# Relative-bias rows computed at the start of the opening, later parameters loaded apart, and the first eight expert numbers written early

### What is the reference?

```python
def first_block(x, ...):
    for i in range(DEPTH):                      # 2
        h = rmsnorm(x, norm_mix[i])
        proj = h @ w_in[i]                      # split: attention, conv, gla
        ...
        x = x + jnp.concatenate([o_da, o_sc, o_g], axis=-1) @ w_out[i]
        x = x + peer(rmsnorm(x, norm_ffn[i]), peer_w_q[i], peer_keys1[i], peer_keys2[i], peer_u[i], peer_v[i])
    return rmsnorm(x, norm_final)

def peer(xn, w_q, keys1, keys2, u, v):
    q = (xt @ w_q).reshape(T, PEER_HEADS, 2, PEER_HALF)
    s1 = jnp.einsum('thd,nd->thn', q[:, :, 0], keys1)
    s2 = jnp.einsum('thd,nd->thn', q[:, :, 1], keys2)
    v1, i1 = lax.top_k(s1, 16); v2, i2 = lax.top_k(s2, 16)
    cand = (v1[..., :, None] + v2[..., None, :]).reshape(T, PEER_HEADS, 256)
    sc, ci = lax.top_k(cand, 16)
    experts = e1 * 128 + e2                     # e1 = i1[ci // 16], e2 = i2[ci % 16]
    ...
    ub = jnp.take(u, eb, axis=0)                # 128 rows of 1024 per token
    hb = jax.nn.gelu(jnp.einsum('tkd,td->tk', ub, xb), approximate=False)
    vb = jnp.take(v, eb, axis=0)
    return jnp.einsum('tk,tkd->td', gb * hb, vb)

# second block, dilated attention: one bias per head and offset
bias_g = rel_bias[g * H_A:(g + 1) * H_A][:, buckets]
```

### Which lines change?

The three filler products go, and the first three bias products stand in their place, with the fourth behind the first transposes. Each of the four has a bank of its own, and ScalarE copies all out behind the rotation tables. The two loads that they need move ahead of the first parameters. Keys and convolution columns of the first layer form a list of their own, loaded one after each of the weight halves 4 to 7; the second tile of x is loaded after half 8. The transposes of the row's first half move between products of the last output chunk, and those of the second half between the two parts of the first query product. For the first head alone, VectorE turns the first eight picks into expert numbers as soon as they are known, under a semaphore of their own, and the other eight later.

```diff
+BIAS_BANKS = (0, 1, 3, 7)
...
-        prompt, params = [], [[], []]
+        prompt, params, later = [], [[], []], []
...
+            ]
+            (params[l] if l else later).extend([
                 (a["peer_keys1"][l], keyn[:, l, 0, :]),
                 (a["peer_keys2"][l], keyn[:, l, 1, :]),
-            ]
+            ])
         for l in range(DEPTH):
             for b in range(2):
-                params[l].append((a["conv_w"][l][:, b * P:(b + 1) * P].rearrange("j p -> p j"), convw[:, l, b, :]))
+                (params[l] if l else later).append(
+                    (a["conv_w"][l][:, b * P:(b + 1) * P].rearrange("j p -> p j"), convw[:, l, b, :]))
...
-            def awake(n):
-
-                for _ in range(n):
-                    nc.tensor.matmul(pb[:, 1, :], ident, tab[:, 0:CH], start=True, stop=True)
-
             def bias_row_sums(ns):
 
                 for n in ns:
                     g, c = bias_columns()[n]
-                    if n >= 2:
-                        pe.wait_ge(bias_taken, n - 1)
-                    nc.tensor.matmul(pb[0:AH, n % 2, 0:c.stop - c.start], buckets[0:NBUCKET + 1, g * AH:(g + 1) * AH],
+                    nc.tensor.matmul(pb[0:AH, BIAS_BANKS[n], 0:c.stop - c.start], buckets[0:NBUCKET + 1, g * AH:(g + 1) * AH],
                                      onehot[0:NBUCKET + 1, c], start=True, stop=True).then_inc(bias_summed, 1)
...
                         turn(f"hT{b}", [xn[:, 0, c * P:(c + 1) * P] for c in range(4 * b, 4 * b + 4)])
+                    bias_row_sums((3,))
...
+                    pe.wait_ge(bias_taken, 4)
                     pe.wait_ge(took[1], given[1].at() + 2)
...
-                    pe.wait_ge(par2_ready, PAR2)
+                    pe.wait_ge(par4_ready, PAR4)
...
-                    pe.wait_ge(onehot_ready, 32)
-                    pe.wait_ge(buckets_set, 1)
-                    bias_row_sums((0, 1))
...
-                    for c in range(2):
-                        half_chunk(outs[c], 1).then_inc(filled[1], 1)
-                    bias_row_sums((2, 3))
-                    for b in range(2):
+
+                    def rows_turned(b):
                         pe.wait_ge(dve_pe, from_dve.add(1))
                         turn(f"xT{b}", [xn[:, 0, c * P:(c + 1) * P] for c in range(4 * b, 4 * b + 4)])
+
+                    half_chunk(outs[0], 1).then_inc(filled[1], 1)
+                    half_chunk(outs[1], 1, between=lambda k: rows_turned(0) if k == 1 else None).then_inc(filled[1], 1)
...
                         n = s0 + part
+                        if part:
+                            rows_turned(1)
...
+            pe.wait_ge(onehot_ready, 32)
+            pe.wait_ge(buckets_set, 1)
+            bias_row_sums((0, 1, 2))
             pe.wait_ge(tab_ready, 16)
             pe.wait_ge(dve_pe, from_dve.add(1))
-            awake(3)
             first_block()
...
+                    if i == 0:
+                        dve.wait_ge(par4_ready, PAR4)
...
+                def places(ks):
+                    V.tensor_single_scalar(cab[:, 0, ks], ci[:, ks], 4, ALU.logical_shift_right).then_inc(own_dve, own.one())
+                    V.tensor_single_scalar(cab[:, 1, ks], ci[:, ks], 15, ALU.bitwise_and).then_inc(own_dve, own.one())
+                    dve.wait_ge(own_dve, own.at())
+                    V.tensor_copy(caf[:, :, ks], cab[:, :, ks]).then_inc(own_dve, own.one())
+                    dve.wait_ge(own_dve, own.at())
+                    for m in range(2):
+                        n = ks.stop - ks.start
+                        V.tensor_tensor(oh[:, m, ks], caf[:, m, ks].unsqueeze(2).broadcast_to([P, n, TOPK]),
+                                        iota_k[:, ks], ALU.is_equal).then_inc(own_dve, own.one())
+
+                def numbers(ks):
+                    dve.wait_ge(own_dve, own.at())
+                    for m in range(2):
+                        n = ks.stop - ks.start
+                        V.tensor_tensor(oh[:, m, ks], oh[:, m, ks], rif[:, m, :].unsqueeze(1).broadcast_to([P, n, TOPK]),
+                                        ALU.mult).then_inc(own_dve, own.one())
+                    dve.wait_ge(own_dve, own.at())
+                    V.reduce_sum(ef[:, :, ks], oh[:, :, ks], AX).then_inc(own_dve, own.one())
+                    dve.wait_ge(own_dve, own.at())
+                    V.scalar_tensor_tensor(out=eidf[:, ks], in0=ef[:, 0, ks], scalar=float(NKEY), in1=ef[:, 1, ks],
+                                           op0=ALU.mult, op1=ALU.add).then_inc(own_dve, own.one())
+                    dve.wait_ge(own_dve, own.at())
+                    return V.tensor_scalar(eid[:, j, ks], eidf[:, ks], float(L * NKEY * NKEY), None, ALU.add)
...
                 V.max_index(ci[:, 0:8], csc[:, j, 0:8], cf).then_inc(own_dve, own.one())
+                if u == 0:
+                    dve.wait_ge(own_dve, own.at())
+                    places(slice(0, 8))
+                    numbers(slice(0, 8)).then_inc(first_experts, 1)
...
+                rest = slice(0 if u else 8, TOPK)
+                places(rest)
                 yield
...
+                numbers(rest).then_inc(eid_ready, 1)
...
                     rotation_tables()
+                    bias_row_copies()
                     copied(4)
...
-                    bias_row_copies((0, 1))
                     taken(h1[:, 0:4, :], blocks(4))
                     conv_columns()
                     taken(h1[:, 6:8, :], blocks(2))
                     row_squares(0)
-                    bias_row_copies((2, 3))
...
+                act.dma_start(buckets[0:NBUCKET, :], a["rel_bias_2"].rearrange("h b -> b h"),
+                              allow_slow_non_contiguous=True).then_inc(onehot_ready, 16)
+                act.dma_start(onehot[0:NBUCKET + 1, 0:ROWW], a["bucket_onehot"]).then_inc(onehot_ready, 16)
                 for src, dst in prompt:
...
                     load_gains()
+                    pool.wait_ge(bias_taken, 4)
+                    pool.dma_start(scratch[:, 0:NBLOCK * P], bias_rows[0:AH, 0:NBLOCK * P]).then_inc(toep_stored, 16)
                     causal(0)
...
-                if k == 0:
+                if n == 0:
+                    pool.wait_ge(first_experts, 1)
+                elif k == (0 if u else TOPK // 2):
                     pool.wait_ge(eid_ready, u + 1)
...
                             small(params[0], par2_ready)
+                        if i == 0 and NHALF <= n < NHALF + len(later):
+                            small(later[n - NHALF:n - NHALF + 1], par4_ready)
+                        if i == 0 and n == 2 * NHALF:
                             sp.dma_start(x[:, 1, :], a["x"][0, P:2 * P, :]).then_inc(x_ready[1], 16)
```

More of the change, by code:

```diff
@@ L424, in program @@
         par_ready, par2_ready = sem("first_parameters_ready"), sem("parameters_ready_0")
-        par3_ready = sem("parameters_ready_1")
+        par3_ready, par4_ready = sem("parameters_ready_1"), sem("keys_ready_0")
         grow_ready = [sem("gains_ready_0"), sem("gains_ready_1")]
@@ L441, in program @@
         topk_ready, eid_ready = sem("best_scores_ready"), sem("expert_numbers_ready")
+        first_experts = sem("first_expert_numbers_ready")
         exp_ready, gel_ready, wgt_ready = sem("exponentials_ready"), sem("gelu_ready"), sem("pick_weights_ready")
@@ L493, in program @@
                 (a["gla_norm"][l].partition_broadcast(P), glarow[:, l, :]),
+            ]
+            (params[l] if l else later).extend([
                 (a["peer_keys1"][l], keyn[:, l, 0, :]),
                 (a["peer_keys2"][l], keyn[:, l, 1, :]),
-            ]
+            ])
         for l in range(DEPTH):
             for b in range(2):
-                params[l].append((a["conv_w"][l][:, b * P:(b + 1) * P].rearrange("j p -> p j"), convw[:, l, b, :]))
+                (params[l] if l else later).append(
+                    (a["conv_w"][l][:, b * P:(b + 1) * P].rearrange("j p -> p j"), convw[:, l, b, :]))
         assert 2 * NHALF + len(params[1]) < 24
-        PAR, PAR2, PAR3 = 16 * len(prompt), 16 * len(params[0]), 16 * len(params[1])
+        PAR, PAR2, PAR3, PAR4 = 16 * len(prompt), 16 * len(params[0]), 16 * len(params[1]), 16 * len(later)
         def steps_of(v):
@@ L2261, in route @@
                 dve.wait_ge(own_dve, own.at())
[L2262 to L2269, removed]
-                yield
[L2271 to L2281, removed]
+                rest = slice(0 if u else 8, TOPK)
+                places(rest)
+                yield
+                numbers(rest).then_inc(eid_ready, 1)
             def dot(n):
@@ L2921, in opening, with bias_row_copies @@
                 def opening():
-                    def bias_row_copies(ns):
-                        for n in ns:
-                            g, c = bias_columns()[n]
+                    def bias_row_copies():
+                        for n, (g, c) in enumerate(bias_columns()):
                             act.wait_ge(bias_summed, n + 1)
```

(5 more changed lines are left out.)

### What does the profiler show before the change?

The page is one execution under the profiler, slowest core; times in us unless marked ns, Lnnn a source line. Parts: engine busy times, 40 slices in busy tenths (PEclk is TensorE's granted clock), DMA queues, the critical chain, the costliest instruction groups (busy, mean ns, idle before and its releaser), DMA issues.

```text
span 3190.4 us, 29811 instructions
## 1 busy us (share of the span) xinstructions
PE 2898.3 (91%) x10184; PEld 1631.4 (51%) x10184; DVE 1723.8 (54%) x3855; ACT 827.7 (26%) x2068; POOL 1214.7 (38%) x1117
## 2 busy tenths in 40 slices
PE   8699888898888988859879989999999999999998
PEld 4344333343333433323324767776776776544675
DVE  4586756867558675656653422223665762221664
ACT  3232212222122221212211321112342442121342
POOL 1487766877767767767761000000000002100000
PEclk9899999999999999999999999999999999999999
DMA  7899999999999999999995545663662752334551
GB/s 233 324 377 391 406 404 405 404 406 394 406 404 394 406 391 405 400 396 409 409 380 184 175 115 136 146 154 93 227 209 78 243 192 101 140 120 143 193 198 66
DMA packets 436209, 882.00 MB, mean 276 GB/s; under 512 B 54411, under 2 KB 219051, under 8 KB 435932
## 3 DMA queue, kind: packets, MB, share of 16 engines
q0 software_dynamic: 150112, 547.27, 43.6%
q1 hardware_dynamic: 282864, 332.52, 31.7%
q10 hardware_dynamic: 3084, 0.31, 0.1%
HBM read 878.85 MB, written 1.16 MB: 276 GB/s over the span
## 4 chain that ended last, share of the span: by engine, by line
PE 54%; DMA 16%; POOL 14%; DVE 7%; issue 6%; ACT 2%; SPq 1%; POOLq 0%; DVEq 0%; ACTq 0%
PE pb L1320 13%; DMA arena<-in_peer_v,arena 9%; PE pb L1222 7%; POOL arena L3507 6%; POOL arena L3520 6%; PE pb L580 6%; PE pb L1402 5%; PE pb L1527 5%; DMA arena<-in_peer_u,arena 5%; PE pb L720 4%; PE pb L1539 3%; PE pb L1372 2%; PE pb L599 2%; DVE arena L2289 1%; ACT arena L3235 1%
## 5 line engine op out<-in xcount | busy, mean ns | idle before, releaser
L1222 PE MATMUL pb<-arena,hT 128*128 128x512 f32 x2016 | 970.8, 615 | 191.0 <-DMA arena<-in_peer_v,arena 161.9
L1222 PEld LDWEIGHTS pb<-arena,hT 128*128 128x128 f32 x2016 | 366.3, 193 | 720.9 <-issue 627.5
L2289 DVE CUSTOM_DVE_ANT_0 arena<-arena,xn 128x1024 f32<-128x1024 f32 x410 | 503.7, 1235 | 347.6 <-DMA arena<-in_peer_u,arena 346.6
L3520 POOL DMA_INDIRECT arena<-in_peer_v,arena x512 | 567.2, 1108 | 211.7 <-issue 125.2
L3507 POOL DMA_INDIRECT arena<-in_peer_u,arena x512 | 555.9, 1086 | 203.8 <-issue 143.2
L3430 POOL TENSOR_TENSOR st<-st,mhalf 128x1 f32<-128x1 f32 (+1 forms) x46 | 35.5, 771 | 1478.7 <-DVE st L1796 1200.8
L720 PE MATMUL pb<-arena,hT 128*128 128x512 f32 x752 | 345.3, 601 | 13.4 <-DVE cells L1716 7.4
L1320 PE MATMUL pb<-arena 128*128 128x256 f32 x1280 | 286.9, 381 | 4.5 <-ACT arena L3201 3.3
L1320 PEld LDWEIGHTS pb<-arena 128*128 128x128 f32 x1280 | 243.3, 191 | 43.2 <-issue 10.0
L720 PEld LDWEIGHTS pb<-arena,hT 128*128 128x128 f32 x752 | 141.0, 192 | 182.9 <-issue 162.4
L1320 PE MATMUL pb<-arena,hT 128*128 128x256 f32 x960 | 224.9, 385 | 10.1 <-DMA arena<-in_ffn_w_up 6.6
(11 more groups left out here) (382 smaller groups left out, 2910.1 us busy)
## 6 DMA issues: line engine op xcount, KB each, us to landing
arena<-in_w_in SPq DMA_DIRECT2D x48, 1024.0 KB, 11.7
arena<-in_ffn_w_gate SPq DMA_DIRECT2D x44, 1024.0 KB, 5.5
arena<-in_ffn_w_up SPq DMA_DIRECT2D x44, 1024.0 KB, 8.1
arena<-in_ffn_w_down SPq DMA_DIRECT2D x44, 1024.0 KB, 10.0
arena<-in_attn_w_in SPq DMA_DIRECT2D x72, 512.0 KB, 6.8
arena<-in_peer_w_q SPq DMA_DIRECT2D x32, 1024.0 KB, 11.7
arena<-in_ret_w_in SPq DMA_DIRECT2D x16, 2048.0 KB, 7.9
arena<-in_w_out SPq DMA_DIRECT2D x16, 1024.0 KB, 11.8
```

The source lines that it names most:

```text
L1222: ins = nc.tensor.matmul(pb[:, 2 * t + half, :], diag[:, n % DIAGS, :], vrow[:, n % RING, half * CH:(half + 1) * CH], start=n % PICKS == 0 ...
L2289: V.tensor_tensor_reduce(out=row, in0=row, in1=xn[:, n // PICKS % NT, :] if n < first else pflat[:, 0:D], scale=1.0, scalar=0.0, op0=ALU.m ...
L3520: G.indirect_dma_start(out=vrow[:, n % RING, :], out_offset=None, in_=table_v, in_offset=bass.IndirectOffsetOnAxis(ap=eid[:, u % 4, k:k + ...
```

### What were the times without the change?

| what | value |
|---|---|
| time, median of 3 runs | 3187.91 us (3186.58 to 3188.94) |
| the profiled execution: its own time, its span | 3192.24 us, 3190.4 us |
| busy share of TensorE, VectorE, ScalarE, GpSimd | 91%, 54%, 26%, 38% |
| granted TensorE clock over the span | 0.979 |
| DMA over the span | 882.00 MB, mean 276 GB/s |
| DMA in the first, second and third slice of 80 us | 233, 324, 377 GB/s |
| DMA in slices 4 to 20 (to about 1600 us) | 391 to 409 GB/s |
| filler products on the identity, start and length | 6.37 us, 5.49 us |
| first eight products with a weight chunk, start and length | 13.24 us, 3.67 us |

### What did the forecast say?

Bounds: a dependent chain to about 116 us, then full DMA engines to about 1600 us. First score 2.0 us earlier plus 1.0 us from early numbers make 3.0 us, 3187.9 to 3185.0 us, range 3180.5 to 3190.0.

### What happened to the run time?

New time over old: 1.0018, so close to no change.

| | before | after |
|---|---|---|
| time, median | 3187.89 us (32 runs, 3181.21 to 3195.28) | 3193.87 us (32 runs, 3189.72 to 3198.37) |
| ratio | | 1.0018, 95% interval 1.0012 to 1.0023 |
| span of the profiled execution | 3190.4 us | 3194.0 us |
| first score (VectorE's first maximum) | 107.04 us | 115.82 us |
| first gather of a row | 116.19 us | 122.76 us |

The changed kernel is 6.0 us slower, or 0.2%: beyond the measurement's uncertainty, though small enough to be classed as the same. It is above the range.

The account below looks back on a forecast made before the run.

Parts of the forecast that it names:

- Their table may land late, and I count 0.5 us lost: Opening: bias products stand ahead of the first transposes in place of the fillers; a late table loses 0.5 us.
- The clock: First eight chunk products: TensorE without fillers at half clock adds 3.67 us, about 3189; chance of slower 0.04.
- Later parameters, 1.0 us for the wait on the fifth weight half: Opening: later loads let the fifth weight half be issued sooner, saving 1.0 us of the 1.26 us wait at 31.36.
- Bias products off the late opening, 0.5 + 1.0 us: Bias products leave two TensorE places, 1.68 and 1.46 us; 0.5 us counted at the first, 1.0 us at the second.
- Early expert numbers, 2.2 us sooner, 1 us more of VectorE, 1.0 us kept: Writing eight numbers early starts gathers 2.2 us sooner; VectorE does about 1 us more before first gathered-row products; 1.0 us kept.
- A shift of the opening is carried through the stretch in which the DMA engines are full: First gathers to about 1600 us: an earlier start is kept only as far as it fills idle transfer time before.

### Why was the prediction wrong?

The forecast was 3.0 us faster: the first score 2.0 us sooner, and 1.0 us from expert numbers written early. Measured were 6.0 us slower, with the first score 8.78 us later.

**The main cause.** Two small loads went to the head of ScalarE's DMA queue: a bucket table read transposed, as 1536 single numbers, and a one-hot table of 222.8 KB. That place alone is enough for the whole loss: with the whole bias part undone the kernel took 3185.5 us, and with the products and fillers undone but the two loads still ahead of the first parameters 3194.9 us, against 3193.9 us for the full change. It was paid in either of two ways. In the changed kernel TensorE's first work is three products that need the two tables, which landed at 15.09 us; the first transposes started at 19.47 us instead of 11.65. With those products moved back, TensorE waited 5.57 us instead for the last of the first parameters, behind the two loads on the same queue. Moving only the products back is therefore worth nothing; both waits go when the loads go back.

**"Their table may land late, and I count 0.5 us lost".** This term, for the bias products placed ahead of the first transposes in place of the fillers, is the step that failed, by its size and by a part that it left out. The low-rank product of the opening started 11.62 us late. The pieces are read off one timeline: 7.82 us until the transposes (the table is waited for until 15.09, 4.38 us more pass with the three products in front), 1.69 us between transposes and first chunk, where the fourth product and the slower transposes stand, and 2.11 us for the first chunk at the lower clock (5.78 us instead of 3.67). The parameters pushed behind the loads were not in the prediction at all. It could have been seen that the trace of before has no landing for either of the two loads, because nobody waited for them; the term had no row under it.

**The clock.** I named it as the way to a slower result, at 3.67 us for the first eight chunk products, and put the time at 3189. In that chunk it cost 2.11 us. The products and transposes ahead of it ran slower too: 4.45 us for six matmuls of 448 columns, which at the 1.68 us for four in the kernel before would take 2.52; 1.46 us for two of 384 columns, which took 1.46 for four; 1.97 us for the transposes instead of 1.21. Added up, 5.5 us, nearly half of the 11.62, go with the lower clock; this is an estimate from these durations, since the column of the granted clock reads 1.00 there. The Trainium skill, "TensorE: Matmul & The Clock Gate", under what is actually happening, has a table of two states, 1.2 and 2.4 GHz, set by how busy the engine has been; the 0.50 of this window agrees. An earlier table alone does not bring the clock back: with the bucket table read as 32 rows the first product started at 9.96 us, and the first chunk still took 6.51 us. What fillers right up to the first product would save was not run.

**Later parameters, 1.0 us for the wait on the fifth weight half.** Keys, convolution columns and the second tile of x were loaded later so that this half would come sooner. The wait of 1.26 us for it is gone, but nothing was gained, because VectorE was as late as the half. The transposes behind need its signal, which comes 24.57 us after the start of the low-rank product in both kernels (41.41 - 16.84 and 53.03 - 28.46); in the changed kernel TensorE waits 1.23 us for it instead. The signal before, then after:

```profile
41.41 0.15 DVE L1716 COPY cells<-tab 128x1 f32<-128x1 f32 x1
```

```profile
53.03 0.15 DVE L1718 COPY cells<-tab 128x1 f32<-128x1 f32 x1
```

The kernel with only the early numbers and the one that also has the later loads agree: their first scores came at 106.37 and 106.34 us.

**Bias products off the late opening, 0.5 + 1.0 us.** Here the forecast was too low at the first place. From the transposes ahead of it to the next chunk the kernel before took 82.25 - 78.99 = 3.26 us and the changed kernel 92.05 - 90.55 = 1.50: 1.76 us came back, since the transposes behind the products had no wait for VectorE that would have hidden them. At the second place, from the start of the chunk ahead to the first score, it was 107.04 - 90.57 = 16.47 us against 115.82 - 100.36 = 15.46: the forecast 1.0 us. The 2.8 us together bring the loss from 11.62 us to 8.78 at the first score.

**Early expert numbers, 2.2 us sooner, 1 us more of VectorE, 1.0 us kept.** The first gather came 2.21 us sooner behind the first score, as forecast. The extra work was 1.58 us instead of 1. So the seventh gather, which waits for the first product with a gathered row, came 1.58 us later. Whether 1.0 us is kept can't be told: alone on the kernel before, the early numbers gave 3185.1 us, ratio 0.9997 (0.9988 to 1.0006).

**A shift of the opening is carried through the stretch in which the DMA engines are full.** That picture held, with the sign turned. The first score was 8.78 us late, the last gather 8.39 us, and the median 6.0 us. The first scores are of one profiled execution each:

| kernel | first score, us | median, us |
|---|---|---|
| bias part undone | 106.34 | 3185.5 |
| before with early numbers only | 106.37 | 3185.1 |
| before | 107.04 | 3187.9 |
| bucket table as contiguous rows | 110.04 | 3189.5 |
| products back, bucket table alone ahead | 112.00 | 3192.2 |
| products back, both loads ahead | 115.49 | 3194.9 |
| changed | 115.82 | 3193.9 |
| changed, with fillers | 116.43 | 3193.1 |

Taking the mean of the first two rows, 9.5 us more at the first score (106.35 to 115.82) are 8.6 us more at the end (3185.3 to 3193.9). The kernel before is 0.7 us later at the first score than the one with the early numbers only, although both do the same up to there: in its profile the granted clock was 0.51 from 56.30 to 58.98 us, and in the changed kernel's 0.50 from 67.90 to 70.55, over the same work, which ran at 1.00 in the profiles of the first two rows:

```profile
56.30:58.98 2.68, 2.68 (x15) 2.62 (x13) 1.01 (x3) 0.41 (x2) 0.00 (x0) 0.51 0.01 3
```

So single profiles differ by up to about 1.4 us for this reason alone, and that much of the 9.5 us may come from it. The way of the loss is seen in the transfers: from 20 to 40 us they moved 183 GB/s instead of 330, and over the first 120 us 214 GB/s instead of 237, or 2.8 MB less. At the 402 GB/s that both kernels move between 500 and 1600 us these take 6.9 us, an estimate next to the 6.0 us measured.

### What carries over to other kernels?

A small load is not a cheap load: before it goes ahead of anything on its queue, count its contiguous pieces, and list all that stands behind it and who waits for that. Before the first work of the engine that paces a chain is made to depend on a load, find that load's landing in a trace; where nobody waited for it, there is no row, and the range has to hold the whole of the possible wait. A move with two uses of one late resource has to be undone in full to be judged: here moving the products that waited only uncovered the next wait. And a wait is worth its length only if nothing else ends at the same time: the wait for the weight half went, and one for VectorE took its place.

### What did the runs show of the hardware?

Transposed single numbers delayed their neighbours far beyond their share of the engines. Read as 32 rows instead (which gives the bias rows other values), the same 6 KB saved 1504 packets and 2.9% of the 16 engines' first 40 us (7.6% to 4.7%, about 1.2 us on each), yet the tables landed 5.1 us sooner (9.96 against 15.09). With the numbers alone ahead, a 64 KB load issued at 1.78 us took 16.5 us to land, against 5.2 us for the same load at 1.27 us in the kernel before. The issuing engine was held up too: the issue of the 8 KB load behind them took 5.04 us instead of 0.60, and 2.79 with the 32 rows. The Trainium skill, "DMA: Bandwidth & Descriptors", in the section on queues, rings and completion order, says that each engine takes turns between its queues, a whole packet of several descriptors at a time, and that on one engine a queue's descriptors are consumed in the order of the ring. By that rule a queue of tiny pieces next to one of weight halves would get few bytes for each turn, and all behind it would wait; the landings here agree, but no run here shows the turns themselves. The cause of the delay stays open to that extent.

The column of the granted clock needs the durations beside it. In the kernel after it reads 1.00 from 15.00 to 22.70 us, while the bias products took the same 4.45 us and the transposes the same 1.97 us as in the kernel with the fillers put back ahead of them, whose column reads 0.50 there.
